# A transformer step with gathered experts: holding back the second half of each value row by two tokens

**Profiler page.** The page is one execution under the profiler, slowest core; times in us unless marked ns, Lnnn a source line. Parts: engine busy times, 40 slices in busy tenths (PEclk is TensorE's granted clock), DMA queues, the critical chain, the costliest instruction groups (busy, mean ns, idle before and its releaser), DMA issues.

```text
span 2331.4 us, 32037 instructions
## 1 busy us (share of the span) xinstructions
PE 1740.8 (75%) x11231; PEld 703.7 (30%) x11231; DVE 1133.5 (49%) x2727; ACT 355.2 (15%) x761; POOL 1241.4 (53%) x1076
## 2 busy tenths in 40 slices
PE   8999888684777868789998888897667223337878
PEld 2555765440012433333333333331112000001212
DVE  1543798888404766463006666681000555551361
ACT  1222232210000122221112223310000000000000
POOL 0000174676767758646568787566233544654665
PEclk9999998897999979899999899999878555558999
DMA  5004585899999989999999999999999999999988
GB/s 221 22 22 180 183 324 182 314 363 355 363 362 361 382 292 399 398 337 380 400 399 363 382 398 398 395 375 373 401 401 401 409 404 404 404 386 353 350 306 322
DMA packets 258555, 784.77 MB, mean 337 GB/s; under 512 B 36593, under 2 KB 45450, under 8 KB 254938
## 3 DMA queue, kind: packets, MB, share of 16 engines
q0 software_dynamic: 150784, 547.43, 61.9%
q1 hardware_dynamic: 106442, 231.08, 26.7%
q10 hardware_dynamic: 1168, 4.23, 0.5%
HBM read 775.80 MB, written 6.81 MB: 336 GB/s over the span
## 4 chain that ended last, share of the span: by engine, by line
PE 36%; DMA 28%; issue 9%; POOL 8%; SPq 8%; DVE 7%; ACT 1%; another core or an unknown queue 1%; POOLq 0%; DVEq 0%; ACTq 0%
DMA arena<-peer_v,idxT 12%; DMA arena<-peer_u,eidx 9%; PE ps L1927 8%; POOL arena L552 8%; PE ps L1614 7%; PE ps L1989 6%; DMA arena<-vn_pool 4%; SPq L514 3%; DVE arena L1366 3%; DMA arena<-kpe_pool 3%; SPq L509 2%; SPq L511 2%; PE ps L1975 2%; PE ps L1854 2%; PE ps L2005 1%
## 5 line engine op out<-in xcount | busy, mean ns | idle before, releaser
L552 POOL DMA_INDIRECT arena<-peer_u,eidx x512 | 669.1, 1307 | 637.8 <-PE ps L1843 275.2
L1366 DVE CUSTOM_DVE_ANT_0 arena<-arena 128x1024 f32<-128x1024 f32 x512 | 619.6, 1224 | 694.7 <-DMA arena<-peer_u,eidx 569.1
L552 POOL DMA_INDIRECT arena<-peer_v,idxT x512 | 517.5, 1011 | 416.8 <-PE ps L1927 303.0
L1927 PE MATMUL ps<-arena 128*32 128x512 f32 x2048 | 552.2, 640 | 115.8 <-DMA arena<-peer_v,idxT 86.0
L1989 PE MATMUL ps<-arena 128*128 128x512 f32 x512 | 309.9, 690 | 46.6 <-DMA arena<-kpe_pool 43.8
L2059 PE MATMUL ps<-arena 128*32 128x512 f32 x512 | 107.1, 908 | 261.7 <-DMA arena<-vn_pool 261.3
L1927 PEld LDWEIGHTS ps<-arena 128*32 128x32 f32 x2048 | 104.2, 114 | 449.3 <-DMA arena<-peer_v,idxT 282.6
L880 ACT ACTIVATE arena<-ps 128x512 f32<-128x512 f32 x256 | 150.3, 596 | 467.0 <-PE ps L1989 299.9
L1614 PE MATMUL ps<-arena 128*128 128x512 f32 (+3 forms) x400 | 171.9, 584 | 0.4 <-DVE arena L1029 0.4
L1975 PE MATMUL ps<-arena 128*32 128x128 f32 x2048 | 151.9, 288 | 20.3 <-issue 12.6
L1989 PEld LDWEIGHTS ps<-arena 128*128 128x128 f32 x512 | 82.6, 201 | 106.9 <-issue 57.2
(11 more groups left out here) (310 smaller groups left out, 1532.8 us busy)
## 6 DMA issues: line engine op xcount, KB each, us to landing
arena<-kt_pool SPq DMA_DIRECT2D x256, 320.0 KB
arena<-vn_pool SPq DMA_DIRECT2D x256, 320.0 KB
arena<-w_q SPq DMA_DIRECT2D x16, 1024.0 KB
arena<-w_in SPq DMA_DIRECT2D x8, 1236.0 KB, 16.1
arena<-w_o SPq DMA_DIRECT2D x16, 512.0 KB, 5.2
arena<-w_q SPq DMA_DIRECT2D x4, 2048.0 KB, 11.2
arena<-peer_u,eidx POOLq DMA_INDIRECT x512
arena<-peer_v,idxT POOLq DMA_INDIRECT x512
```

What stands on the lines that cost most here:

```text
L552: pool.indirect_dma_start(ring[:, q % RING, :], None, table, bass.IndirectOffsetOnAxis(ap=index, axis=0)).then_inc(g[q % RING], 16)
L1366: V_.tensor_tensor_reduce(rows, rows, x, 1.0, 0.0, ALU.mult, ALU.add, acc[:, k:k + 1]).then_inc(u_used, 1)
L1927: return T_.matmul(ps[32 * j:32 * j + 32, i, :], W32[:, j, c, :], ring[:, q % RING, 512 * i:512 * i + 512], start=(c == 0), stop=(c == 31) ...
```

**Starting point.**

- median of 3 runs: 2342.89 us (2341.26 to 2349.16)
- profiled execution, its own time: 2333.19 us
- span of its profile: 2331.4 us
- busy: PE, DVE, ACT, POOL: 1740.8 us (75%), 1133.5 us (49%), 355.2 us (15%), 1241.4 us (53%)
- DMA traffic: 784.77 MB, mean 337 GB/s
- `peer_v` gathers (L552): 512, 1011 ns of GpSimd each
- value matmuls (L1927): 2048 records for 512 tokens x 2 halves, 552.2 us busy
- idle before the value matmuls: 115.8 us, of it 86.0 us for the gathered rows

**Task.**

```python
expert = jnp.take_along_axis(cand_i, best_pos, axis=-1)
gate = jax.nn.softmax(best_s, axis=-1)
u = peer_u[expert]
act = jax.nn.gelu(jnp.einsum('thkd,td->thk', u, xb, preferred_element_type=jnp.float32), approximate=False)
return jnp.einsum('thk,thkd->td', (gate * act).astype(peer_v.dtype), peer_v[expert])
```

**Modification.** The order of the halves in a value phase.

Up to two tokens' second halves are held instead of one. When two are held, the older one is issued with the next token: behind its first half where the token's number modulo 4 is 0 or 1, and in front of it, also in front of the wait for its row, where it is 2 or 3. All that is held is issued ahead of a `between` step and at the end of the phase. The matmuls themselves, the ring and the gathers are unchanged.

```diff
-                late = None
+                def finish(k):
+                    half(k, 1).then_inc(v_used, 1)
+
+                held = []
                 for k in range(P):
                     q = v_row(b, k)
                     if k in between:
-                        if late is not None:
-                            half(late, 1).then_inc(v_used, 1)
-                            late = None
+                        for h in held:
+                            finish(h)
+                        held = []
                         between[k]()
+                    behind = held.pop(0) if len(held) == 2 else None
+                    if behind is not None and k % 4 >= 2:
+                        finish(behind)
                     pe.wait_ge(g[q % RING], 16 * (q // RING + 1))
                     half(k, 0)
-                    if late is not None:
-                        half(late, 1).then_inc(v_used, 1)
-                    late = k
+                    if behind is not None and k % 4 < 2:
+                        finish(behind)
+                    held.append(k)
                     if beside:
                         beside(k)
-                half(late, 1).then_inc(v_used, 1)
+                for h in held:
+                    finish(h)
```

**Forecast.** The prediction took the row gathers on the DMA engines to bound the value phases. A 3 us credit for overlap and a 4 us charge for late slots and reserve gave +1 us on 2342.9, about 2344 us, range 2332 to 2358.

**Outcome.** Run time went up by 0.92%.

The changed kernel takes 2358.09 us (median of 18 runs, 2342.82 to 2372.41); the kernel before took 2339.96 us beside it (18 runs, 2325.43 to 2391.81). The ratio is 1.0092, 95% interval 1.0068 to 1.0117: slower by 0.9%. The ratio is taken from fast runs alone, so it is not the quotient of the two medians, which is 1.0077.

What follows compares the result with a forecast made beforehand.

Steps and rivals of the forecast that it cites:

- the gathers, not TensorE, set the pace: In the four value phases the row gathers, not the arithmetic, set the pace: 1.30 us a row at 404 GB/s.
- the halves may overlap more where they queue up: In the value phases, column-group order 0,2,1,3 brings a group back after four halves, so queued halves may overlap more.
- credited 3 us: Gain from more overlap: 3 us credited, out of at most 11 us in phase 1 and 6 us in phase 0.
- charged 4 us for the late slots: Loss of 4 us for ring slots released later and the smaller reserve at phase 3's stops for decode rows, together.
- tokens 2 and 3 of every four release their slot one row, 1.27 us, later: In the value phases these tokens free their ring slot one token, about 1.27 us, later, and GpSimd waits for such releases.
- some five rows, 6.5 us of transfers: Behind a waiting gather some five rows, 6.5 us of transfers, are still under way, hiding most of the delay.
- 128 rows in 172 us, 1.34 us each: Value phase 0's pace, set against 1.30 us a row at full DMA rate; at that rate it would shrink 6 us.
- 1.30 us for a row at the full rate: Time to gather one row of 0.524 MB at the full DMA rate of 404 GB/s.
- looked for the cost in phase 3: In value phase 3 stops for decode rows leave the DMA share at 0.87; the smaller reserve may show, within the 4 us.
- strongest way to slower: Half of 58 phase 0 waits, as many in phase 3, pass on a quarter of 1.27 us; decode rows 3 us: 2364 us.

**Why the prediction missed: the ring slots come free later.**

The kernel became slower: 2358.1 against 2340.0 us, ratio 1.0092, interval 1.0068 to 1.0117. The forecast was next to no change, 2344 us, in a range of 2332 to 2358; the result lies just past its upper end.

**The main cause.** Holding two second halves returns ring slots to GpSimd later. The next gathers are issued later, and the DMA engines, which set the pace, are less full. Three results show it. With the matmuls in their old order and only the reports of use made later, the kernel took 1.0069 times the time before (1.0027 to 1.0110), and its value phase 1 took 234.1 us, against 233.2 in the changed kernel and 226.3 before. And with nine ring slots instead of eight the new order cost next to nothing: 1.0015 against 1.0016 for the old order in one pair, 0.9983 against 0.9967 in another. The traces show the path: in value phase 1 a slot was held for 4.54 us instead of 3.15 from the first use of its row to its release, a gather started 8.09 us ahead of the use of its row instead of 9.59, and the time with fewer packets under way than DMA engines rose from 23.6 to 52.5 us.

**The prediction said that the gathers, not TensorE, set the pace.** Right. In value phase 1 the new order took 9.5 us off TensorE's busy time (215.5 to 206.0 us), and the phase grew by 6.9 us. The same 86.7 to 86.8 MB moved, at 372 instead of 383 GB/s.

**It said that the halves may overlap more where they queue up.** Right where a step of the decode scores made four halves wait together: there seven matmul records took 1.47 us in the old order and eight took 1.07 us in the new one. In value phase 0, without such steps, TensorE's busy time stayed at 135.1 us. The Trainium skill states the rule in "TensorE: Matmul & The Clock Gate", section "Why this matters for your kernels": matmuls whose outputs lie in distinct column groups run concurrently. The trace agrees.

**It credited 3 us for that.** Wrong, and in the direction of a gain. With nine slots, where the new order doesn't suffer from its late slots, it still was no faster than the old one: the same in one pair (1.0015 against 1.0016), 0.16% more in the other (0.9983 against 0.9967), both within their intervals. No gain of TensorE was seen to be passed on. With eight slots its waits for a gathered row in phase 1 went from 6.4 us in 3 to 15.9 us in 18.

**It charged 4 us for the late slots. This is the step that failed.** The mechanism was named and the size was missed. The medians differ by 18 us; the four value phases of the two profiles differ by 12.6 us (944.8 to 957.4), and the kernel with late reports alone has 955.2 us there. Two parts of the charge were too small.

First, how late. The prediction let tokens 2 and 3 of every four release their slot one row, 1.27 us, later, which is 0.64 us on average. In value phase 0 that was about right: a slot was held 0.72 us longer (2.52 to 3.24). In phase 1 it was 1.39 us longer (3.15 to 4.54), because there a step of the decode scores stands behind every second token, and the second halves of the odd tokens now wait behind it. With the older half always issued before the next wait, so that no report waited for one row more but half of them for a step, the slot was held for 4.33 us, the kernel took 1.0101 times the time before (1.0055 to 1.0147) and phase 1 took 236.0 us.

Second, how much of it is hidden. The prediction said that some five rows, 6.5 us of transfers, stay under way behind a gather that waits. That was read from value phase 0 alone, and even there the phase grew by 2.6 us. In phase 1 the row gathers share the engines with the loads of the key units (73.9% and 24.8% of the engines' time), and the lost lead was not covered: the engines were short of packets for 29 us more. With nine slots the lead came back to 9.2 us, the shortage to 26.6 us and phase 1 to 226.0 us. How a lead 1.5 us shorter turns into just 6.9 us of phase is not worked out here.

**It gave value phase 0 its 128 rows in 172 us, 1.34 us each.** A misreading: that stretch holds 484 of the phase's 512 matmul records. The phase took 181.7 us, 1.42 us a row, so the even 1.27 us from one token to the next, read in one place, was not its pace. By the forecast's own 1.30 us for a row at the full rate, phase 0 had 15 us of room and not 6; no kernel here came near to using it, so this did not make the miss.

**It looked for the cost in phase 3,** where the DMA share was 0.87 in the last 101 us. Wrong place: that phase took 236.8 us before and 236.4 after. The cost lies in phases 0, 1 and 2: +2.6, +6.9 and +3.5 us. They repeat in two kernels with the change in phase 1 alone and in the three others alone: where it was off, phases 0, 1 and 2 took 180.8, 228.6 and 297.7 us; where it was on, 184.7, 232.6 and 302.9 us. What lowered the DMA share in phase 3 was not pursued; later slots did not lengthen the phase.

**Its strongest way to slower** was that half of GpSimd's 58 waits in phase 0, and as many in phase 3, pass on a quarter of a row's time, with 3 us more for the decode rows; that gave 2364 us. The result lies nearer to that than to the forecast, and late slots are the cause in both. But the nearness is in part luck: this sum left out phase 1, which grew most, and had more than half of its cost in phase 3, which had none.

**What stays open.** Of the 18 us, the value phases account for 12.6. The stretch between value phases 1 and 2 took 276.4 us before and 287.5 after. It ranged from 274.3 to 301.3 us over ten profiles, and took 300.9 us in a kernel whose phase 1 was unchanged. So its growth can't be laid to the change by single profiles. Other stretches between the phases shrank by 7.9 us in all. The change in phase 1 alone gave 1.0036 (1.0003 to 1.0069), in the other phases alone 1.0017 (0.9988 to 1.0047); how the whole splits between them stays within these intervals. With nine slots the new order kept 0.9 and 1.9 us of its loss in phase 0, which is about the 1.7 us by which that phase differs among kernels of the old order.

**What to carry to other kernels.**

When the transfers set the pace, judge a new order of the compute by when it gives buffers back, not by how fast it runs: here 9.5 us less TensorE work in a stretch came with 6.9 us more time. A reserve read from an even stretch doesn't hold in one where the consumer works in turns and other loads share the engines: here a slot was held 0.72 us longer in the even phase and 1.39 us longer in the one with steps between. If an order needs its inputs longer, price it together with one buffer more: here a ninth slot brought the new order back to within 0.2% of the old one, and gave the old order itself 0.3% in one pair and nothing in the other.

**What the runs showed of the hardware.**

Four halves in four different 32-column groups (1,3,0,2) ran as eight records of 128 x 512 in 1.07 us, and in 1.06 us where the groups came as 3,1,0,2 or 1,3,2,0. Where one group came twice among the four (1,0,2,1 or 3,2,0,3), seven records took 1.47 us and the eighth ended 1.90 us after the first had started; a record alone takes 0.59 us. The second half in the same group is what I take to hold the train up.

The data rate of phase 1 followed how early the gathers were issued, even near its top: 383 GB/s with a DMA share of 1.01 and a lead of 9.6 us before, 372 GB/s at 0.99 and 8.1 us with the change, 386 and 381 GB/s with nine slots and leads of 10.7 and 9.2 us. The step from 1.01 to 0.99 looks like nothing, and was 7 us.
